# A whole-model kernel on one core: both P.V calls of a head pair in one stretch, rope and low parts at other steps

## The chip, the cores and the metric

The kernel runs on one core of one Trainium2 chip. The metric is device time in microseconds (us), from the runtime's own measurement; the median of three runs is given. The profile is of one further execution, taken by the hardware profiler.

## The reference, cut to what matters

The input is a sequence of 512 tokens of width 1024. A first block of two layers, then a second block of one layer, run in float32. Each layer of the first block is a gated feed-forward part, a mixer and another feed-forward part:

```python
h = rmsnorm(x, mix_norm[l])
proj = h @ w_in[l]                      # pooled 256, then q, k, v of 768 each
y_pool = multiscale_pool(v_pool, pool_w[l], pool_scale[l])
q, k = apply_partial_rope(q, cos, sin), apply_partial_rope(k, cos, sin)
y_attn = dilated_mixture_attention(q, k, v)     # 12 heads of 64
x = x + concatenate([y_pool, y_attn]) @ w_out[l]
```

The attention mixes three dilated windows; in effect it is a softmax over 512 keys with a bias by distance. The change lies in the two mixers of the first block.

## The kernel before

Activations are held transposed: 8 tiles of 128 channels by 512 tokens. Weights come as a stream of units, each 1024 by 128. GpSimd splits each unit into a high and a low part (`wh` by a first pass, line 643, then `wl` by a subtraction, line 648), and TensorE multiplies in three passes, `wh` by `xh`, `wh` by `xl`, `wl` by `xh` (lines 684 to 686, `split_product`). A unit has 8 blocks of three such matmuls. GpSimd has two slots for units; it starts on the next unit when TensorE has finished with the one two back.

The mixer, `mixer1`, is written once per engine: for TensorE (line 816), ScalarE (line 1372) and VectorE (line 1820). The order of work is written out by hand, engine by engine, and held together by semaphores; each engine goes through its queue in order. The heads go in six pairs, `j` from 0 to 5 (`PAIRS`), and each pair in eight steps, `s` from 0 to 7; `g = 8 * j + s`. A step is one head of the pair (`s % 2`) and one tile of 128 queries (`s // 2`).

In step `g` TensorE issues: the score pair (`scores`, lines 840 and 841, two matmuls into bank 5 or 2); some blocks of the projections of the next pair (`fill`, `FILL[s]` blocks, 24 in all: the Q unit, the K unit and the V unit, 8 each; in step 0 they stand ahead of the scores, and the last pair has none); and the transpositions of the exponentials of two steps back (`turn(g - 2)`, line 856). P.V is `values(h)`, line 871: 16 matmuls of 128 by 64 weights for one half of the queries of both heads; half calls `2 * j` and `2 * j + 1` belong to pair `j`. Before, `values(2 * j)` stands in step 6 of pair `j` and `values(2 * j + 1)` in step 2 of the next pair. `value_turn` (line 849) turns the values in step 1, `reciprocal_rows` (line 880) turns the softmax's reciprocals in step 3, and `pooled_map` (line 889) is done twice in the last pair, in steps 1 and 4. In the last pair a few blocks of the output projection (`out_blocks`) stand in for fills in steps 0 and 1.

VectorE takes the minimum of each score tile (line 1913) and does the rope of the next pair's queries and keys out of the projections' banks (`rope`: one multiplication by the cosine, line 1834, four by the sine, line 1837, one addition, line 1842), the low parts of queries and keys (`low_q`, line 1851; `low_k`, line 1857), normalisation (`normalise`, line 1895) and the low part of the output (`low_output`, line 1899). ScalarE copies the turned tiles out of PSUM (`copy_turn`, line 1381), takes exponentials (line 1407), makes the high parts (`high_q`, line 1363; `high_k`, line 1369, in step 6, part 0 ahead of the exponential and part 1 behind it), copies the values (line 1413) and the P.V numerators (`numerators`, line 1392).

What waits for what, around the change:

- `scores` of step 0 waits for the next pair's `low_q` and for `low_k` part 0, that of step 1 also for `low_k` part 1.
- `low_k` waits for `high_k`, `high_k` for the keys' rope.
- `copy_turn` waits for the transpositions and for the P.V call two before.
- `reciprocal_rows` waits for ScalarE's copy of the values (same bank), the second `pooled_map` for VectorE's `pool_low` (line 1885) of the first, and that for ScalarE's scaling of the first (line 1426).

Of the kernel before, what the change touches and what calls it, by code (L numbers as in the profile page):

```python
# [51 lines left out]
PAIRS = 6  # L52
# [6 lines left out]


SQUARE_BANK = 4
FILL = (4, 4, 4, 4, 2, 2, 2, 2)
OUT_EARLY = {0: (2, 3), 1: (4,)}

NKV = 2
# [24 lines left out]
def down_bank(m):  # L90
# [37 lines left out]
               low_q=(13, 27, 47),  # L128
               keys=15,
               gv=(15, 19, 24, 28),  # L130
               values=17,
# [88 lines left out]
def build(nc, d):  # L220

    ctx = ExitStack()
    with ctx:
# [454 lines left out]
        def _(pe):  # L678
# [137 lines left out]
            def mixer1(l):  # L816
# [87 lines left out]
                for j in range(PAIRS):  # L904
                    work = [(n, k) for n in range(3) for k in range(KT)] if j < PAIRS - 1 else []
                    for s in range(8):
                        g = 8 * j + s
                        if (s == 0 or g == 1) and work:
                            fill(j, work, FILL[s])
                        scores(g)  # L910
                        if s > 0 and g != 1 and work:
                            fill(j, work, FILL[s])
                        if j == PAIRS - 1 and s in OUT_EARLY:
                            out_blocks(0, OUT_EARLY[s], s == 0)
                        if s == 1:
                            value_turn(j)
                        if g == 2:
                            pe.wait_ge(proj_read, l * U_PROJ + 5)
                        if g >= 2:
                            turn(g - 2)  # L920
                        if s == 2 and j > 0:
                            values(2 * j - 1)
                        if s == 3 and j > 0:
                            reciprocal_rows(j - 1)
                        if s == 6:
                            values(2 * j)
                        if j == PAIRS - 1 and s in (1, 4):
                            pooled_map(s // 4)
# [397 lines left out]
        def _(act):  # L1326
# [45 lines left out]
            def mixer1(l):  # L1372
                high_q(l * PAIRS, 0)
                high_k(l * PAIRS, 0, 0)
                high_k(l * PAIRS, 0, 1)

                def copy_turn(g):
                    h, a, i = g // 4, g % 2, (g // 2) % 2
                    act.wait_ge(tr_done, l * STEPS + (g + 4))
                    act.wait_ge(pv_done, l * HALVES + (h + 1))  # L1380
                    nc.scalar.activation(turned(h)[:, 4 * a:4 * a + 4, P * i:P * (i + 1)],
                                         B[(3, 4)[g % 2]][:, :].rearrange("p (k n) -> p k n", k=NQ), ACT.Copy)\
                        .then_inc(pte_done, 1)

                def spread_reciprocals(j):
                    act.wait_ge(rec_done, l * PAIRS + (j + 1))
                    nc.scalar.activation(recb[:, :, :], srec[:, :].rearrange("p (c a) -> p c a", a=1)
                                         .to_broadcast([P, 8, HD]), ACT.Copy).then_inc(rb_done, 1)

                def numerators(j):  # L1390
                    act.wait_ge(pv_done, l * HALVES + (2 * j + 4))
                    nc.scalar.activation(on[:, :], B[7][:, :], ACT.Copy).then_inc(num_done, 1)

                def high_output(j):
                    act.wait_ge(on_done, l * PAIRS + (j + 3))
                    nc.scalar.activation(mh1[:, 2 + j, :], on[:, :], ACT.Copy).then_inc(mh_done, 1)

                for j in range(PAIRS):
                    e, more = j % 2, j < PAIRS - 1
                    for s in range(8):  # L1400
                        g = 8 * j + s
                        if g >= 2:
                            copy_turn(g - 2)
                        if s == 6 and more:
                            high_k(l * PAIRS + (j + 1), 1 - e, 0)
                        act.wait_ge(t_done, l * STEPS + (g + 3))
                        nc.scalar.activation(sc[:, g % 3, :], sc[:, g % 3, :], ACT.Exp, bias=smin[:, s:s + 1],
                                             scale=-1.0, accum_out=sden[:, e, s:s + 1]).then_inc(exp_done, 1)
                        if s == 1 and j > 0:
                            spread_reciprocals(j - 1)  # L1410
                        if s == 2:
                            act.wait_ge(vt_done, l * PAIRS + (j + 1))
                            nc.scalar.activation(vtok[:, e, :, :], B[6][:, :].rearrange("p (k n) -> p k n", k=NQ),
                                                 ACT.Copy).then_inc(vtok_done, 1)
                        if s == 3 and j > 0:
                            numerators(j - 1)
                        if s == 4 and more:
                            high_q(l * PAIRS + (j + 1), 1 - e)
                        if s == (5 if more else 6) and j > 0:
                            high_output(j - 1)  # L1420
                        if s == 6 and more:
                            high_k(l * PAIRS + (j + 1), 1 - e, 1)
                        if s in (2, 5) and not more:
                            t = s // 5
                            act.wait_ge(poolmm_done, l * 2 + (t + 1))
                            nc.scalar.activation(mh1[:, t, :], B[1][:, :], ACT.Identity,
                                                 scale=poolscale[:, l, t:t + 1]).then_inc(mh_done, 1)
                copy_turn(STEPS - 2)
                copy_turn(STEPS - 1)
                spread_reciprocals(PAIRS - 1)  # L1430
                numerators(PAIRS - 1)
                high_output(PAIRS - 1)

# [247 lines left out]
        def _(dve):  # L1681
# [138 lines left out]
            def mixer1(l):  # L1820
# [25 lines left out]
                def low_q(pair, e):  # L1846

                    dve.wait_ge(qk_hi, pair * 6 + 2)
                    for a in range(2):
                        r, o = slice(HD * a, HD * (a + 1)), slice(HD * (1 - a), HD * (2 - a))  # L1850
                        V.scalar_tensor_tensor(qs[o, e, a, :], qk[r, 0, :], -SCALE, qs[r, e, a, :].bitcast(F32),
                                               ALU.mult, ALU.subtract).then_inc(qk_lo, 1)
# [49 lines left out]
                for j in range(PAIRS):  # L1902
                    e, more = j % 2, j < PAIRS - 1
                    pair, u = l * PAIRS + (j + 1), u0 + (5 + j * 3)
                    slot = (1 + j) % 2
                    for s in range(8):
                        g = 8 * j + s
                        dve.wait_ge(s_done, l * STEPS + (g + 1))
                        dve.wait_ge(tr_done, l * STEPS + (g + 1))
                        dve.nop().then_inc(dve_turn, 1)  # L1910
                        off = 384 - P * (s // 2)

                        V.tensor_tensor_reduce(sc[:, g % 3, :], B[(5, 2)[g % 2]][:, :], band[:, off:off + T], 1.0,  # L1913
                                               3.0e38, ALU.add, ALU.min, smin[:, s:s + 1]).then_inc(t_done, 1)
                        if s == 0:
                            v_out(l * PAIRS + j, u0 + (2 + j * 3 if j == 0 else 4 + j * 3), B[6 if j == 0 else j % 2])
                        if j == 0 and s < 2:
                            pool_out(s)
                        if s == 1 and j > 0:
                            reciprocals(j - 1)  # L1920
                        if s == 4 and j > 0:
                            normalise(j - 1)
                        if s in (2, 3) and more:
                            rope(pair, 0, u, B[slot], s - 2)
                        if s in (4, 5) and more:
                            rope(pair, 1, u + 1, B[1 - slot], s - 4)
                        if s == 6 and more:
                            low_q(pair, 1 - e)
                            low_k(pair, 1 - e, 0)
                        if s == 7 and more:  # L1930
                            low_k(pair, 1 - e, 1)
                        if s in (3, 6) and not more:
                            pool_low(s // 6)
                        if s == 7 and j > 0:
                            low_output(j - 1, j if more else 7)
                reciprocals(PAIRS - 1)
                normalise(PAIRS - 1)
                low_output(PAIRS - 1, 8)
# [523 lines left out]
```

## Time and profile before

| | |
|---|---|
| median of three runs | 2534.15 us (2533.71 to 2534.66) |
| profiled execution, its own time | 2537.26 us |
| its span, first to last instruction | 2535.4 us |
| mean granted TensorE clock | 0.995 of full speed |
| TensorE matmul busy | 2518.0 us (99%) |
| VectorE, ScalarE, GpSimd busy | 52%, 22%, 60% |

Busy time is the union of the instructions' spans on an engine. Matmuls are pipelined, so the spans of neighbours overlap; the distance from one start to the next is what an instruction costs its queue. The mixers of the two layers lie at about 370 to 565 and 1320 to 1515 us of the span.

### The profile page before, as it was taken

To read this page: it belongs to the slowest core of one execution; us is meant where nothing else is said; L and a number is where in the kernel's file an instruction comes from. 1 tells how busy PE (TensorE), PEld (TensorE's weight loads), DVE (VectorE), ACT (ScalarE), POOL (GpSimd) and SP (SyncE) were. 2 spreads that over 40 slices of the span, in tenths; PEclk is the share of its full clock that TensorE was granted. 3 is DMA by queue.
4 is the path that set the end of the run, shared out by engine and by line. 5 is a ranking of instruction groups with operands and counts; after the bars stand their busy time and mean duration, and the time that the engine had idled before them with its cause. 6 is when DMAs were issued, how large, how long until landed. Compare 5 with 4: busy or idle time off the path is not lost.

```text
span 2535.4 us, 33139 instructions
## 1 busy us (share of the span) xinstructions
PE 2518.0 (99%) x11989; PEld 2065.4 (81%) x11989; DVE 1326.0 (52%) x1566; ACT 567.1 (22%) x1033; POOL 1517.5 (60%) x858
## 2 busy tenths in 40 slices
PE   9999999999999999999999999999999999999998
PEld 7888888778888888888888778888887877888887
DVE  5555527656555314555227667555327656655512
ACT  2111014662111001110014652111012565111000
POOL 6666666436666666666666436666665323666664
PEclk9999999999999999999999999999999999999999
DMA  5223322113232232232322113233324111223232
GB/s 175 99 92 99 98 93 75 59 41 99 93 99 96 95 100 94 97 99 92 99 92 77 57 43 99 98 116 99 98 93 150 45 49 41 93 99 98 92 100 75
DMA packets 66149, 228.75 MB, mean 90 GB/s; under 512 B 8720, under 2 KB 11408, under 8 KB 65680
## 3 DMA queue, kind: packets, MB, share of 16 engines
q1 hardware_dynamic: 64496, 225.67, 27.3%
q10 hardware_dynamic: 1568, 1.88, 0.2%
q8 instruction: 61, 1.00, 0.2%
q14 instruction: 24, 0.20, 0.0%
HBM read 225.43 MB, written 2.10 MB: 90 GB/s over the span
## 4 chain that ended last, share of the span: by engine, by line
PE 99%; DVE 1%; issue 0%; ACT 0%; DVEq 0%; ACTq 0%
PE bank L684 28%; PE bank L686 28%; PE bank L685 28%; PE bank L712 2%; PE bank L871 2%; PE bank L856 2%; PE bank L718 1%; PE bank L840 1%; PE bank L841 1%; PE bank L1123 1%; PE bank L1108 1%; PE bank L1099 0%; PE bank L1100 0%; PE bank L703 0%; PE bank L1010 0%
## 5 line engine op out<-in xcount | busy, mean ns | idle before, releaser
L648 POOL TENSOR_TENSOR wl<-raw,wh 128x1024 fp32r<-128x1024 f32 x412 | 1035.3, 2513 | 36.4 <-DVE xl L1754 2.0
L643 POOL TENSOR_SCALAR wh<-raw 128x1024 fp32r<-128x1024 f32 x412 | 444.4, 1079 | 962.8 <-PE bank L686 920.0
L684 PE MATMUL bank<-xh,wh 128*128 128x512 f32 x2088 | 815.6, 391 | 0.0
L685 PE MATMUL bank<-xl,wh 128*128 128x512 f32 x2088 | 813.1, 389 | 0.0
L686 PE MATMUL bank<-xh,wl 128*128 128x512 f32 x2088 | 813.0, 389 | 0.0
L686 PEld LDWEIGHTS bank<-xh,wl 128*128 128x128 f32 x2088 | 391.9, 188 | 82.6
L684 PEld LDWEIGHTS bank<-xh,wh 128*128 128x128 f32 x2088 | 392.0, 188 | 81.3 <-issue 0.3
L685 PEld LDWEIGHTS bank<-xl,wh 128*128 128x128 f32 x2088 | 392.0, 188 | 80.4
L684 PE MATMUL bank<-acth,wh 128*128 128x512 f32 (+1 forms) x902 | 346.4, 384 | 0.0
L685 PE MATMUL bank<-actl,wh 128*128 128x512 f32 (+1 forms) x902 | 346.2, 384 | 0.0
L686 PE MATMUL bank<-acth,wl 128*128 128x512 f32 (+1 forms) x902 | 346.2, 384 | 0.0
L1786 DVE TENSOR_TENSOR un<-bank,rstd 128x512 f32<-128x512 f32 x110 | 76.0, 691 | 485.7 <-PE bank L686 485.7
L1796 DVE TENSOR_TENSOR un<-gn,un 128x512 f32<-128x512 f32 x110 | 310.1, 2819 | 0.0
L1356 ACT ACTIVATE gn<-gn 128x512 f32<-128x512 f32 x110 | 69.8, 634 | 981.7 <-DVE gn L1786 981.7
L1759 DVE SCALAR_TENSOR_TENSOR x<-bank,x 128x512 f32<-128x512 f32 x63 | 43.5, 691 | 450.2 <-PE bank L686 447.2
L684 PEld LDWEIGHTS bank<-acth,wh 128*128 128x128 f32 x902 | 169.5, 188 | 33.6
L685 PEld LDWEIGHTS bank<-actl,wh 128*128 128x128 f32 x902 | 169.5, 188 | 33.5
L686 PEld LDWEIGHTS bank<-acth,wl 128*128 128x128 f32 x902 | 169.5, 188 | 33.3
L1795 DVE TENSOR_TENSOR acth<-gn,un 128x512 f32 (+1 forms) x110 | 123.9, 1126 | 0.0
L1348 ACT ACTIVATE xh<-x,gains 128x512 fp32r<-128x512 f32 x48 | 34.7, 724 | 397.9 <-DVE x L1759 397.9
L1913 DVE CUSTOM_DVE_ANT_0 sc<-bank,band 128x512 f32<-128x512 f32 x96 | 66.3, 690 | 86.1 <-PE bank L841 78.9
L1798 DVE TENSOR_TENSOR actl<-un,acth 128x512 f32 (+1 forms) x110 | 86.5, 787 | 12.7
(300 smaller groups left out, 2376.0 us busy)
## 6 DMA issues: line engine op xcount, KB each, us to landing
raw<-in_stream SPq DMA_DIRECT2D x412, 512.0 KB, 3.7
w1k<-in_w1k SPq DMA_DIRECT2D x1, 2048.0 KB, 9.1
x<-in_x SPq DMA_DIRECT2D x3, 512.0 KB, 7.1
w1v_low<-in_w1v SPq DMA_DIRECT2D x1, 1024.0 KB, 6.7
w1v_high<-in_w1v SPq DMA_DIRECT2D x1, 1024.0 KB, 8.7
out_dram<-x SPq DMA_DIRECT2D x4, 256.0 KB, 2.6
out_dram<-x SPq DMA_DIRECT2D x1, 768.0 KB, 3.7
x<-in_x SPq DMA_DIRECT2D x2, 256.0 KB, 5.7
```

Source lines behind the costliest of these rows:

```text
L643: nc.gpsimd.tensor_scalar(wh[:, h, :, :], src, 1.0, 1.0, ALU.mult, ALU.mult)\
L648: nc.gpsimd.tensor_tensor(wl[:, h, :, :], src, wh[:, h, :, :].bitcast(F32), ALU.subtract).then_inc(split_done, 1)
L684: mm = nc.tensor.matmul(bank, wh[:, slot, k, :], rh, start=start, stop=False)
L685: mm = nc.tensor.matmul(bank, wh[:, slot, k, :], rl, start=False, stop=False)
L686: return nc.tensor.matmul(bank, wl[:, slot, k, :], rh, start=False, stop=stop)
L712: nc.tensor.matmul(banks[e][:, :], w[:, e, k, :], xh[:, k, :], start=(k == 0 and w is wh), stop=False)
L1356: nc.scalar.activation(gn[:, e, :], gn[:, e, :], ACT.Silu).then_inc(silu_done, 1)
L1786: V.tensor_tensor(dst[:, e, :], B[2 * e + j][:, :], rstd[:, :], ALU.mult)\
L1795: V.tensor_tensor(h, gn[:, e, :], un[:, e, :], ALU.mult).then_inc(act_part, 1)
L1796: V.tensor_tensor(un[:, e, :], gn[:, e, :], un[:, e, :], ALU.mult).then_inc(act_part, 1)
L1798: V.tensor_tensor(lo, un[:, e, :], h.bitcast(F32), ALU.subtract).then_inc(act_done, 1)
L1913: V.tensor_tensor_reduce(sc[:, g % 3, :], B[(5, 2)[g % 2]][:, :], band[:, off:off + T], 1.0, 3.0e38, ALU.add, ALU.min, smin[:, s:s + 1]).t ...
```

## The change

TensorE: from pair 1 on, both half calls of the pair before stand together in step 2, ahead of that step's transpositions; only the last pair keeps a half call in step 6. `FILL` gives one block less to step 2 and one more to step 4. ScalarE: the queries' high parts go from step 4 to step 2, and the numerators' copy waits for the low part of the output of the pair before. VectorE: the queries' rope is done whole in step 2 (it was in steps 2 and 3), their low parts in step 3 (was 6), and the low part of the output in step 1 of the pair after (was step 7).

```diff
-FILL = (4, 4, 4, 4, 2, 2, 2, 2)
+FILL = (4, 4, 3, 4, 3, 2, 2, 2)
...
+                        if s == 2 and j > 0:
+                            values(2 * j - 2)
+                            values(2 * j - 1)
                         if g >= 2:
                             turn(g - 2)
-                        if s == 2 and j > 0:
-                            values(2 * j - 1)
                         if s == 3 and j > 0:
                             reciprocal_rows(j - 1)
-                        if s == 6:
+                        if s == 6 and j == PAIRS - 1:
                             values(2 * j)
...
                 def numerators(j):
                     act.wait_ge(pv_done, l * HALVES + (2 * j + 4))
+                    if j:
+                        act.wait_ge(ml_done, l * 8 + (j + 1 if j < PAIRS - 1 else 8))
...
-                        if s == 4 and more:
+                        if s == 2 and more:
                             high_q(l * PAIRS + (j + 1), 1 - e)
...
-                        if s in (2, 3) and more:
-                            rope(pair, 0, u, B[slot], s - 2)
+                        if s == 2 and more:
+                            rope(pair, 0, u, B[slot])
                         if s in (4, 5) and more:
                             rope(pair, 1, u + 1, B[1 - slot], s - 4)
+                        if s == 3 and more:
+                            low_q(pair, 1 - e)
                         if s == 6 and more:
-                            low_q(pair, 1 - e)
                             low_k(pair, 1 - e, 0)
...
-                        if s == 7 and j > 0:
-                            low_output(j - 1, j if more else 7)
+                        if s == 1 and j > 1:
+                            low_output(j - 2, j - 1)
+                        if s == 7 and not more:
+                            low_output(j - 1, 7)
```

## Rows read from the trace of the kernel before

**Rows 1.** The page, busy time, share of the span and instructions by engine.

```profile
PE 2518.0 (99%) x11989; PEld 2065.4 (81%) x11989; DVE 1326.0 (52%) x1566; ACT 567.1 (22%) x1033; POOL 1517.5 (60%) x858
```

**Rows 2.** Timeline of TensorE, pair 0, steps 5 and 6: start, us, engine, line, tiles.

```profile
416.10 0.60 PE L856 MATMUL bank<-ident,sc 128*128 128x128 f32 x4
...
417.00 0.40 PE L684 MATMUL bank<-xh,wh 128*128 128x512 f32 x1
...
418.39 0.60 PE L856 MATMUL bank<-ident,sc 128*128 128x128 f32 x4
...
421.37 0.40 PE L684 MATMUL bank<-xh,wh 128*128 128x512 f32 x1
```

**Rows 3.** Timeline of TensorE's weight loads inside one P.V call.

```profile
419.41 0.14 PEld L871 LDWEIGHTS bank<-pt,vtok 128*64 128x64 f32 x2
...
419.62 0.14 PEld L871 LDWEIGHTS bank<-pt,vtok 128*64 128x64 f32 x2
```

**Rows 4.** Timeline of TensorE, the last P.V call of the layer.

```profile
557.23 0.40 PE L686 MATMUL bank<-mh,wl 128*128 128x512 f32 x1
557.62 1.95 PE L871 MATMUL bank<-sq,vtok 128*64 128x256 f32 x16
```

**Rows 5.** Timeline of TensorE, pair 1 step 6 to pair 2 step 1.

```profile
447.16 0.60 PE L856 MATMUL bank<-ident,sc 128*128 128x128 f32 x4
...
451.52 0.60 PE L856 MATMUL bank<-ident,sc 128*128 128x128 f32 x4
...
455.54 0.48 PE L840 MATMUL bank<-ks,qs 128*128 128x512 f32 x1
```

**Rows 6.** Timeline of ScalarE, pair 1, step 6.

```profile
448.29 1.27 ACT L1369 ACTIVATE ks<-qk 64x512 fp32r<-64x512 f32 x2
...
450.42 1.29 ACT L1369 ACTIVATE ks<-qk 64x512 fp32r<-64x512 f32 x2
```

**Rows 7.** Timeline of VectorE, pair 1, step 7.

```profile
451.76 0.69 DVE L1857 TENSOR_TENSOR kl<-qk,ks 64x512 fp32r<-64x512 f32 x1
```

**Rows 8.** Timeline of GpSimd, the split after pair 1's last fill.

```profile
451.88 1.48 POOL L643 TENSOR_SCALAR wh<-raw 128x1024 fp32r<-128x1024 f32 x1 [6.65 <-PE bank L686]
453.45 2.71 POOL L648 TENSOR_TENSOR wl<-raw,wh 128x1024 fp32r<-128x1024 f32 x1
```

**Rows 9.** Timeline of VectorE, the second layer, rope of its first pair.

```profile
1343.02 0.70 DVE L1837 TENSOR_TENSOR ropet<-bank,sinr 32x512 f32<-32x512 f32 x1
1343.87 1.69 DVE L1842 TENSOR_TENSOR qk<-ropet 128x512 f32<-128x512 f32 x1 [0.15 <-DVE ropet L1837]
```

**Rows 10.** Timeline of GpSimd, the same stretch.

```profile
1341.48 1.05 POOL L643 TENSOR_SCALAR wh<-raw 128x1024 fp32r<-128x1024 f32 x1 [1.91 <-PE bank L686]
1342.61 2.40 POOL L648 TENSOR_TENSOR wl<-raw,wh 128x1024 fp32r<-128x1024 f32 x1
```

**Rows 11.** Timeline of TensorE, pair 4 step 7 and pair 5 step 1.

```profile
537.82 0.60 PE L856 MATMUL bank<-ident,sc 128*128 128x128 f32 x4
...
540.47 0.48 PE L840 MATMUL bank<-ks,qs 128*128 128x512 f32 x1
```

**Rows 12.** Timeline of TensorE, pair 5, steps 2 to 4.

```profile
543.92 0.60 PE L856 MATMUL bank<-ident,sc 128*128 128x128 f32 x4
...
546.90 0.60 PE L856 MATMUL bank<-ident,sc 128*128 128x128 f32 x4
...
548.24 0.60 PE L856 MATMUL bank<-ident,sc 128*128 128x128 f32 x4
548.79 1.10 PE L889 MATMUL bank<-padded,poolw 128*128 128x512 f32 x2
```

**Rows 13.** Timeline of VectorE, pair 5, step 3.

```profile
547.90 0.75 DVE L1885 SCALAR_TENSOR_TENSOR ml<-bank,poolscale,mh 128x512 fp32r<-128x512 f32 x1
```

**Rows 14.** Timeline of ScalarE, pair 5, step 2.

```profile
545.76 0.58 ACT L1413 ACTIVATE vtok<-bank 128x512 f32<-128x512 f32 x1
546.24 0.69 ACT L1426 ACTIVATE mh<-bank,poolscale 128x512 fp32r<-128x512 f32 x1
```

## Prediction

> **What bounds the kernel now.** The page comes first: TensorE is busy for 99% of the span [rows 1], so time changes only where TensorE's own queue gets shorter or where it is made to wait. Next the timeline of TensorE in the first block's mixer, where the reader is to see that each instruction starts as the one before lets it: a step without P.V goes from its four transpositions to the next step's first fill matmul in 417.00 - 416.10 = 0.90 us [rows 2]. The other engines' rows are read for one thing only, how late each operand of TensorE becomes ready. I write T(s) and S(s) for the transpositions (of the scores two steps back) and the score pair issued in step s of a pair, and count pairs from 0 to 5; there are two layers, with the same pattern.
>
> **What is removed: entries into and exits from P.V.** A call of `values` costs, with its surroundings, (421.37 - 418.39) - (417.00 - 416.10) = 2.98 - 0.90 = 2.08 us [rows 2]. Inside a call its two-head groups start 419.62 - 419.41 = 0.21 to 0.22 us apart [rows 3]; eight are 1.73 us. So about 0.35 us of a call is entry and exit, and a call that follows directly on another costs 1.73 us. Ten calls do so now (pairs 1 to 5, two layers): 3.5 us. The stretch is also entered from a fill matmul and no longer from a transposition. The only such entry in the trace takes 557.62 - 557.23 = 0.39 us [rows 4], but it sits at a wait for a copy; the lower bound is the plain matmul distance, about 0.23 us, so 0.15 us per stretch is unknown. I take the middle: 0.42 us for each of ten, 4.2 us saved, bounds 3.5 and 5.0.
>
> **What is moved at no cost.** Fill counts still sum to 24 blocks; the K unit now ends in the first block of step 4 and the V unit still in step 7. The queries' rope is six VectorE operations in step 2, of 0.7 us each [rows 9], behind that step's minimum: my estimate is that it ends 6 us after S(2); it lies beside three fill blocks (2.1 us) and the double P.V (3.8 us), behind which T(2) starts at about 6.4. ScalarE comes to `high_q` another 2.4 us later, after copy, exponential and value copy [rows 12, 14]. `low_output` goes to step 1, whose fills cover it; the new wait of `numerators` is for that subtraction, two steps earlier. DMA issues do not change. If this cover were gone, the first thing late would be the exponential of step 3, which TensorE wants two steps later.
>
> **Where a wait appears: the keys' last low part.** Step 6 loses its P.V, so T(6) to T(7) shrinks from 451.52 - 447.16 = 4.36 us [rows 5] to 0.90 and two fill blocks, 418.39 - 417.00 = 1.39, together 2.29 us [rows 2]. What hangs on T(6) doesn't shrink: ScalarE's copy, then `high_k` part 0 at 448.29 - 447.16 = +1.13, exponential, `high_k` part 1 at +3.26 [rows 6], and `low_k` part 1 at 451.76 - 447.16 = +4.60 [rows 7]. All times here are from T(6). S(1) of the next pair waits for that `low_k`. TensorE now wants S(1) at 455.54 - 447.16 - 2.07 = +6.31 [rows 5]; `low_k` of 0.69 us [rows 7] and about 0.14 us to TensorE (548.65 to 548.79, [rows 12, 13]) would give +5.43. Alone that is hidden, with 0.9 us to spare.
>
> But GpSimd's split moves too, since its unit ends at T(7). It begins 451.88 - 451.52 = 0.36 us after T(7) [rows 5, 8]: was +4.72, becomes +2.65. Its first pass lasts 1.05 [rows 10] to 1.48 us, its subtraction starts 0.09 us later [rows 8]. Before, `low_k` part 1 began 0.12 us ahead of the first pass and escaped [rows 7, 8]. Now the subtraction runs from about +4.1 to +6.5 (2.40 us, [rows 10]), and `low_k` part 1, ready at +4.60, falls into it. What that does to a VectorE operation with two SBUF inputs: the rope's addition at 1343.87 began inside a subtraction that ended at 1345.01 and itself ended at 1345.56, having taken 1.69 us in place of 0.69 [rows 9, 10]. So `low_k` ends 0.55 us after the subtraction, at +7.05, and S(1) starts at +7.19: 0.88 us of waiting. Bounds: first pass 1.05 us gives 0.6; first pass 1.48 and a subtraction of 2.71 [rows 8] give 1.3. Four pairs per layer (0 to 1, up to 3 to 4): 3.5 us per layer.
>
> The Trainium skill, page "SBUF — State Buffer", section "SBUF: two separate sides", says that VectorE and GpSimd share a port pair as an exclusive lock and that the loser is fully blocked. The trace agrees, with the 1.69 us above [rows 9]; if the blocked operation ran its whole 0.69 us only after the lock, each of these waits would be 0.14 us longer.
>
> Into the last pair there are no fills, so less lies between: S(0) follows T(7) at once, at +2.65, but waits for `low_k` part 0, which follows `high_k` part 0 (+1.13, 1.28 us, then 0.04 and 0.69 and 0.14) and releases it at +3.27, 0.62 us late. S(1) would then be due 540.47 - 537.82 = 2.65 us after T(7) [rows 11], at +4.94, and comes at +7.19. Both together are 2.25 us per layer (bounds 1.9 and 2.7).
>
> **A second wait: the pooled map in the last pair.** T(2) now comes after the double P.V, and without fills steps 3 and 4 are short. From T(2) TensorE reaches the pooled map's second matmul after 0.90 [rows 2] + (548.24 - 546.90) + (548.79 - 548.24) = 2.79 us [rows 12]. The map waits for `pool_low` of the first half, which waits for ScalarE's scaling, which in ScalarE's order stands behind copy, exponential and the value copy and starts 546.24 - 543.92 = 2.32 us after T(2) [rows 12, 14]. It ends at +3.01, `pool_low` takes 0.75 us [rows 13], and with 0.04 and 0.14 us between engines the map starts at about +3.94. That is 1.15 us late, taken as 1.1; bounds 0.8 and 1.3 for a ScalarE that is 0.3 us quicker or 0.2 slower. The reciprocals' rows wait in front of it, for the value copy: that ends 2.42 us after T(2) [rows 14], they could go at 1.35 and go at 2.56. This 1.2 us is the same time, not a second one (the bit that the map waits already now is in its 0.55). All later exponentials then come in time.
>
> **Sum.** Saved 4.2; waits 2 x (4 x 0.88 + 2.25 + 1.1) = 13.7; net 9.5 us slower. Against the profiled execution, 2537.3 us (span 2535.4 and 1.9 around it), that is 2546.8; that execution lies 3.1 us above the median 2534.15, so I forecast 2543.7 us. With all bounds on either side: 10.0 - 5.0 = 5 us and 18.5 - 3.5 = 15 us, 2539 to 2549. A change of 0.2% (5 us) is about what can be told from none here.
>
> **Rivals.** (a) `low_k` part 1 escapes the subtraction, because ScalarE's chain runs a little earlier or GpSimd starts later (0.5 us decides). For it: the whole wait hangs on that overlap. Against: +4.60 and +0.36 repeat in each pair of the trace. Waits left: 2 x (0.62 + 1.1) = 3.4, net -0.8 us: 2533.4.
> (b) Faster: ScalarE and VectorE keep up everywhere, and a stretch saves its full 0.50 us: -5.0 us, 2529.1, at the edge of what can be told. It needs T(6)'s followers to be released some 2 us earlier than in rows 6, for instance if exponential and `high_k` were not queued behind the copy. It decides if no wait of over 0.1 us is seen at S(0), S(1) and the map.
> (c) The joined stretch saves nothing: the second call pays its entry again. Nothing in rows 3 shows such a pause, but two calls in a row are not in the trace. Then only the waits remain: +13.7 us, 2547.9.
>
> **Chances.** Forecast 0.67, (a) 0.20, (b) 0.06, (c) 0.07. The range reaches down to (a) and up to the forecast's upper bound: 2533.0 to 2549.0. Forecast and (c) are slower by over 0.2%, except 0.01 at the forecast's lowest edge; (a) is no difference; (b) lies at the limit and is split, 0.04 faster and 0.02 not: slower 0.73, same 0.23, faster 0.04.
>
> **What would show it.** Right: in the changed trace one P.V group of 32 matmuls in steps 2 of pairs 1 to 5; a gap of about 0.9 us before S(1) of pairs 1 to 4, and about 2.2 us in all before S(0) and S(1) of pair 5, VectorE's key subtraction stretched to some 2.4 us beside a GpSimd subtraction; 1.1 us before the reciprocals' rows or the map in pair 5. Wrong: key subtractions of 0.69 us and S(1) on time (a), or a pause of 0.3 us in the middle of the 32 matmuls (c). What could upset the forecast most is the order of two events 0.2 us apart: if another queue shifts GpSimd's start by half a microsecond, eight waits vanish at once.

## The result and the profile after

The changed kernel takes 2550.98 us (median of 6 runs, 2549.09 to 2552.89); the kernel before, run beside it, 2534.62 us (6 runs, 2533.71 to 2536.29). The ratio is 1.0063, 95% interval 1.0052 to 1.0074: slower by 16.4 us. The forecast was 2543.7 us with a range up to 2549.0. The sign held, and so did most places of the waits; the size did not, and one place was missing, pair 0.

The two mixers are best compared by themselves. From pair 0's first score matmul to the layer's last reciprocals' rows the kernel before takes 559.49 - 400.57 = 158.92 us in each layer, the changed one 566.83 - 399.97 = 166.86 us. Both layers together: 317.84 against 333.67 us, 15.8 us more. The rows are of TensorE's timeline, the first two of the kernel before, the second two of the changed kernel:

```profile
400.57 0.39 PE L840 MATMUL bank<-ks,qs 128*128 128x512 f32 x1
...
559.49 0.33 PE L880 MATMUL bank<-ident,recb 128*128 128x128 f32 x1
```

```profile
399.97 0.39 PE L840 MATMUL bank<-ks,qs 128*128 128x512 f32 x1
...
566.83 0.33 PE L880 MATMUL bank<-ident,recb 128*128 128x128 f32 x1
```

Who made TensorE wait, in the changed kernel (us in total, times, longest). Line numbers are up by one to three. The first, third and fourth rows are new against the kernel before; the second and fifth stood there too, the second with 5.5 us. The profile counts only idle time beyond a matmul's modelled end; the waits in the text below go from start to start, less the usual distance, and come out somewhat longer:

```profile
PE bank L840 <- DVE kl L1860: 9.5, 14, 1.4
PE bank L1124 <- ACT ptb L1504: 6.8, 4, 3.3
PE bank L840 <- DVE smin L1916: 3.0, 4, 1.3
PE bank L880 <- ACT vtok L1416: 2.1, 2, 1.1
PE bank L703 <- DVE acth L1948: 2.1, 1, 2.1
```

**Pairs 1 to 3.** TensorE, VectorE and GpSimd in pair 1, against [rows 5, 7, 8]:

```profile
450.13 0.60 PE L856 MATMUL bank<-ident,sc 128*128 128x128 f32 x4
...
452.42 0.60 PE L856 MATMUL bank<-ident,sc 128*128 128x128 f32 x4
...
457.25 0.50 PE L840 MATMUL bank<-ks,qs 128*128 128x512 f32 x1 [0.57 <-DVE kl L1860]
```

```profile
454.71 2.48 DVE L1860 TENSOR_TENSOR kl<-qk,ks 64x512 fp32r<-64x512 f32 x1 [0.86 <-ACT ks L1370]
```

```profile
452.78 1.39 POOL L643 TENSOR_SCALAR wh<-raw 128x1024 fp32r<-128x1024 f32 x1 [3.34 <-PE bank L686]
454.25 2.40 POOL L648 TENSOR_TENSOR wl<-raw,wh 128x1024 fp32r<-128x1024 f32 x1
```

Counted from T(6) at 450.13: T(7) at +2.29, the first pass at +2.65, the subtraction from +4.12 to +6.52, `low_k` part 1 from +4.58 to +7.06, S(1) at +7.12. The prediction had +2.29, +2.65, +4.1 to +6.5, +4.60 to +7.05, +7.19. From T(0) of pair 2 at 456.08 to S(1) are 1.17 us instead of 0.35: 0.82 us of waiting. The held operation ended 0.54 us behind the subtraction; the prediction took 0.55.

**Into the last pair and the reciprocals' rows.** TensorE, pair 4 step 7 to pair 5 step 3, against [rows 11, 12]:

```profile
540.04 0.60 PE L856 MATMUL bank<-ident,sc 128*128 128x128 f32 x4
540.92 0.50 PE L840 MATMUL bank<-ks,qs 128*128 128x512 f32 x1 [0.28 <-DVE kl L1860]
...
542.87 0.60 PE L856 MATMUL bank<-ident,sc 128*128 128x128 f32 x4
544.84 0.50 PE L840 MATMUL bank<-ks,qs 128*128 128x512 f32 x1 [1.37 <-DVE kl L1860]
...
553.09 0.60 PE L856 MATMUL bank<-ident,sc 128*128 128x128 f32 x4
554.75 0.63 PE L880 MATMUL bank<-ident,recb 128*128 128x128 f32 x4 [1.06 <-ACT vtok L1416]
```

S(0) comes 0.88 and S(1) 1.97 us after the transpositions, where 0.35 is usual: 0.53 and 1.61 us. The rows of the reciprocals come 1.66 us after T(3), where 0.44 is usual: 1.22 us.

**Pair 0,** where the prediction missed. VectorE, GpSimd and TensorE:

```profile
412.50 4.09 DVE L1854 SCALAR_TENSOR_TENSOR qs<-qk,qs 64x512 fp32r<-64x512 f32 x2 [0.44 <-ACT qs L1364]
416.62 0.69 DVE L1916 CUSTOM_DVE_ANT_0 sc<-bank,band 128x512 f32<-128x512 f32 x1
...
423.73 2.80 DVE L1860 TENSOR_TENSOR kl<-qk,ks 64x512 fp32r<-64x512 f32 x1 [0.44 <-ACT ks L1370]
```

```profile
412.20 1.05 POOL L643 TENSOR_SCALAR wh<-raw 128x1024 fp32r<-128x1024 f32 x1 [2.64 <-PE bank L686]
413.33 2.72 POOL L648 TENSOR_TENSOR wl<-raw,wh 128x1024 fp32r<-128x1024 f32 x1
```

```profile
415.51 0.60 PE L856 MATMUL bank<-ident,sc 128*128 128x128 f32 x4
417.38 0.50 PE L840 MATMUL bank<-ks,qs 128*128 128x512 f32 x1 [1.27 <-DVE smin L1916]
```

`low_q`, now in step 3, runs into the split that starts when TensorE ends the K unit: 4.09 us for two operations that take 1.4 elsewhere. The minimum of step 4's scores stands behind it in VectorE's queue and starts at 416.62; the score pair of step 6 needs its bank and waits 1.52 us. Everything behind is late: score pair 7 waits 0.46 us, the keys' rope ends later, `low_k` part 0 now also falls into a subtraction (2.80 us), and the next pair's S(0) and S(1) wait 1.28 and 0.53 us. Together 3.8 us per layer.

### The profile page after: what moved, and what is told of

Read it like the earlier page. It is cut to its first block, busy times and chain, and to the rows that moved or that the text cites. A ratio compares the mean times of both kernels' runs of the same rounds, so it can differ in the third digit from the quotient of the medians.

```text
span 2547.8 us, 33149 instructions
## 1 busy us (share of the span) xinstructions
PE 2514.1 (99%) x11989; PEld 2061.3 (81%) x11989; DVE 1341.7 (53%) x1566; ACT 566.3 (22%) x1033; POOL 1515.7 (59%) x858
## 4 chain that ended last, share of the span: by engine, by line
PE 94%; DVE 3%; ACT 2%; issue 1%; DVEq 0%; ACTq 0%
PE bank L684 27%; PE bank L685 27%; PE bank L686 27%; PE bank L712 2%; PE bank L871 2%; PE bank L856 1%; PE bank L718 1%; DVE kl L1860 1%; PE bank L1124 1%; PE bank L840 1%; ACT ks L1370 1%; PE bank L1109 1%; PE bank L841 1%; DVE ropet L1840 1%; PE bank L1100 0%
```

## The experiments

All times are medians beside runs of the kernel before (pooled medians 2534.5 us for e1 to e4, 2534.8 us for the others). "Mixers" is the sum of both layers, measured as above: 317.8 before, 333.7 changed. The lines of the diffs leave out the semaphore calls.

| run | median us | ratio, 95% interval | mixers us |
|---|---|---|---|
| e1_one_input | 2539.5 | 1.0020 (1.0011 to 1.0030) | 322.2 |
| e2_v_late | 2541.8 | 1.0030 (1.0019 to 1.0041) | 325.1 |
| e3_turn_first | 2549.3 | 1.0060 (1.0043 to 1.0077) | 331.5 |
| e4_lowq_pair0 | 2544.5 | 1.0040 (1.0025 to 1.0054) | 327.6 |
| e5_mended | 2530.6 | 0.9984 (0.9975 to 0.9993) | 314.1 |
| e6_pv_alone | 2552.6 | 1.0068 (1.0052 to 1.0083) | 333.5 |
| e7_nosub_after | 2534.1 | 0.9995 (0.9985 to 1.0005) | 317.5 |
| e8_nosub_before | 2535.3 | 1.0000 (0.9990 to 1.0011) | 317.9 |

**e1_one_input.** Changed kernel, low parts from one SBUF operand:

```diff
-V.scalar_tensor_tensor(qs[o, e, a, :], qk[r, 0, :], -SCALE, qs[r, e, a, :].bitcast(F32), ALU.mult, ALU.subtract)
+V.tensor_scalar(qs[o, e, a, :], qk[r, 0, :], -SCALE, 1.0, ALU.mult, ALU.mult)
...
-V.tensor_tensor(kl[r, e, a, :], qk[r, 1, :], ks[r, e, a, :].bitcast(F32), ALU.subtract)
+V.tensor_scalar(kl[r, e, a, :], qk[r, 1, :], 1.0, 1.0, ALU.mult, ALU.mult)
```

> The changed kernel with the low parts of queries and keys written by VectorE operations with one SBUF input (a scaled copy) instead of two; the subtraction of the high part is left out, so low parts are wrong in value. Theory (VectorE's two-input operations are held up while GpSimd runs its split): each low part takes about 0.7 us or less again, the waits of score pairs in pairs 0 to 4 (8.4 us per layer in the changed kernel's trace) fall to at most 0.6 per layer, and only the 1.2 us before the reciprocals' rows stays: the two mixers together about 15 us shorter than in the changed kernel, total near the kernel before, 2534 to 2537. Rival 1 (the waits come from the queue order of ScalarE and VectorE, not from GpSimd): low parts short, but score pairs still wait over 5 us per layer, total over 2545. Rival 2 (a one-input operation is held up as well): low parts still 2 to 3 us long, total as the changed kernel, 2551.

The mixers are 11.5 us shorter than in the changed kernel, where 15 were expected, and not in the expected way. VectorE and GpSimd, pair 1:

```profile
451.31 1.95 DVE L1859 TENSOR_SCALAR kl<-qk 64x512 fp32r<-64x512 f32 x1 [1.13 <-ACT ks L1370]
```

```profile
450.58 2.39 POOL L648 TENSOR_TENSOR wl<-raw,wh 128x1024 fp32r<-128x1024 f32 x1
```

The one-input operation takes 0.42 us elsewhere, and 1.95 us here: it too is held up until the subtraction ends at 452.97, and ends 0.29 us after it, where the two-input form ends about 0.5 us after. Rival 2 was right about the hold, wrong about the time. What was won is this: in pair 0 `low_q` takes 1.62 us in place of 4.09 and that pair is back at 23.3 us, and S(1) of pairs 1 to 4 waits 0.3 us in place of 0.5 to 0.8. Into the last pair S(1) still waits 1.4 us. So this run does not separate the theories; "two inputs" was too narrow a rule.

**e7_nosub_after and e8_nosub_before** do. GpSimd's subtraction covers 4 of each 128 columns for the units split during the pairs; the other columns keep old values:

```diff
-nc.gpsimd.tensor_tensor(wl[:, h, :, :], src, wh[:, h, :, :].bitcast(F32), ALU.subtract)
+nc.gpsimd.tensor_tensor(wl[:, h, :, 0:columns], src[:, :, 0:columns],
+                        wh[:, h, :, 0:columns].bitcast(F32), ALU.subtract)
```

> The changed kernel with GpSimd's subtraction in the split cut to 4 of each 128 columns for the units split during the mixers' pairs, so most of those low weights are stale and the output is wrong; the first pass stays. Theory (VectorE's low parts wait for that subtraction): the keys' low part 1 takes 0.7 us, up to 1.3 where it meets the first pass; no wait of the score pairs of step 1; 0.5 us into the last pair (ScalarE's chain alone) and 1.2 us before the reciprocals' rows remain; each mixer about 159.5 us from first score pair to last reciprocals' rows, against 167.2. Rival (ScalarE's late high parts set the score pairs' waits): low part short, waits of 0.8 us in pairs 1 to 3 still there, mixers over 164 us.

> The kernel before with the same cut of GpSimd's subtraction (output wrong in the same way), as the control: there the low parts met no subtraction on TensorE's path, so every theory expects both mixers unchanged at 159.3 us each and the total at 2534.5 within 2 us. If it were faster, GpSimd had a cost in the kernel before too and the reading of the run beside it would have to be corrected by it.

VectorE and GpSimd in the changed kernel with the cut, pair 3:

```profile
508.00 0.69 DVE L1861 TENSOR_TENSOR kl<-qk,ks 64x512 fp32r<-64x512 f32 x1 [0.86 <-ACT ks L1371]
```

```profile
506.06 1.38 POOL L643 TENSOR_SCALAR wh<-raw 128x1024 fp32r<-128x1024 f32 x1 [6.84 <-PE bank L687]
507.53 0.25 POOL L648 TENSOR_TENSOR wl<-raw,wh 128x32 fp32r<-128x32 f32 x1
```

`low_k` part 1 takes 0.69 us and is in time. In pairs 1 and 2 of both layers another operation of GpSimd, of the pooling, still stretches it (1.47 and 1.73 us), without a wait at S(1). Both mixers are back at 317.5 us, 16.2 less than in the changed kernel; the same cut in the kernel before changes nothing (317.9). Of the waits only 0.5 us at pair 5's S(0) and the reciprocals' 1.2 us are left. ScalarE's chain alone, the rival, is not the cause of the rest.

**e4_lowq_pair0.** Changed kernel, VectorE:

```diff
-if s == 3 and more:
+if s == (3 if j else 6) and more:
     low_q(pair, 1 - e)
```

> The changed kernel with the queries' low parts of pair 0 alone back in step 6. Theory (in pair 0 they run into GpSimd's split of the K unit's successor, take 4.1 us for two and hold up the minimum that the next score pair needs): score pairs 6 and 7 of pair 0 no longer wait (2.0 us per layer), the keys' rope comes earlier and the 1.8 us before the next pair's first two score pairs shrink to 0.8 as in the later pairs: 3 us less per layer, 6 us in all, about 2545. Rival (pair 0 is late for its extra work, the pooled evacuations, not for the low parts): at most 1 us less per layer.

Mixers 6.1 us shorter; no score pair waits for a minimum. VectorE, pair 0:

```profile
418.83 1.41 DVE L1854 SCALAR_TENSOR_TENSOR qs<-qk,qs 64x512 fp32r<-64x512 f32 x2
```

Pair 0, S(0) to the next pair's S(0), falls from 26.61 to 23.33 us, and S(1) then waits 0.82 us, as in the later pairs. This is nearly the whole of the miss.

**e2_v_late.** Changed kernel, TensorE:

```diff
-FILL = (4, 4, 3, 4, 3, 2, 2, 2)
+FILL = (4, 4, 3, 2, 3, 2, 2, 4)
```

> The changed kernel with fill counts 4,4,3,2,3,2,2,4: two blocks go from step 3 to step 7, so that GpSimd's split of the next pair's unit starts 1.4 us later after the transpositions of step 6, and the score pair of step 1 is wanted 1.4 us later. Theory: the key's low part 1 meets at most the first pass, not the subtraction; the 0.8 us waits of pairs 1 to 3 and the 2.1 us into the last pair go, pair 0's query low parts still collide: about 5 us less per layer, total about 2541. Rival (the waits are ScalarE's chain alone): the same gain in time wanted would remove the 0.8 us waits too, but the low part would have been 0.7 us long beside them; here it must be seen to change from some 2.4 us to at most 1.2 us.

VectorE and GpSimd, pair 1:

```profile
454.71 0.88 DVE L1860 TENSOR_TENSOR kl<-qk,ks 64x512 fp32r<-64x512 f32 x1 [0.86 <-ACT ks L1370]
```

```profile
454.00 1.05 POOL L643 TENSOR_SCALAR wh<-raw 128x1024 fp32r<-128x1024 f32 x1 [3.35 <-PE bank L686]
455.14 2.71 POOL L648 TENSOR_TENSOR wl<-raw,wh 128x1024 fp32r<-128x1024 f32 x1
```

0.88 us in place of 2.48, and no wait for a low part of the keys anywhere. Pairs 1 to 3 last 28.38 us each, against 28.77 before and 29.21 in pairs 2 and 3 of the changed kernel. That 28.77 - 28.38 = 0.39 us is what one joined stretch saves. In pair 0 the wait for the minimum grew to 2.86 us, which no theory had, and TensorE ran at the lower clock behind it (see the last section): pair 0 lasts 27.74 us in place of 26.61. So a layer is 4.3 us shorter, and not 5.

**e3_turn_first.** Changed kernel, TensorE, last pair alone:

```diff
-if s == 2 and j > 0:
+if s == 2 and 0 < j < PAIRS - 1:
     values(2 * j - 2)
     values(2 * j - 1)
 if g >= 2:
     turn(g - 2)
+if s == 2 and j == PAIRS - 1:
+    values(2 * j - 2)
+    values(2 * j - 1)
```

> The changed kernel with, in the last pair alone, the transpositions of step 2 ahead of the double P.V instead of behind it. Theory: ScalarE's chain copy, exponential, value copy starts at the end of the first half call, so the 1.2 us wait before the reciprocals' rows goes in both layers and nothing else changes: 2.4 us less than the changed kernel, about 2548.5. Rival (the wait is another, such as the reciprocals' spreading or the pooled map): the wait stays at 1 us or more.

The wait is gone, and the mixers are 2.15 us shorter. TensorE, pair 5:

```profile
553.34 0.60 PE L856 MATMUL bank<-ident,sc 128*128 128x128 f32 x4
553.78 0.60 PE L880 MATMUL bank<-ident,recb 128*128 128x128 f32 x4
```

**e6_pv_alone.** Kernel before, TensorE:

```diff
+if s == 2 and j > 0:
+    values(2 * j - 2)
+    values(2 * j - 1)
 if g >= 2:
     turn(g - 2)
-if s == 2 and j > 0:
-    values(2 * j - 1)
...
-if s == 6:
+if s == 6 and j == PAIRS - 1:
     values(2 * j)
```

> The kernel before with one part of the change: both half calls of P.V in step 2 of the next pair ahead of its transpositions; fills, rope, high and low parts stay where they were. Theory (the later pairs' waits come from the shorter step 6 alone, pair 0's from moving the queries' low parts): pairs 1 to 3 wait 0.8 us for the key's low part 1, pair 0 as well and no more, 2.1 us into the last pair, 1.2 us before the reciprocals' rows, and no score pair waits for a minimum: 6.6 us of waits per layer less 1.95, together 9.3 us slower than before, about 2544. Rival (the moved rope and low parts cause the later waits): those waits absent, total near 2533.

Pair 0 behaves as expected: 23.33 us, no wait for a minimum. The later pairs are worse than expected, and the sum is 15.7 us and not 9.3: S(1) of pairs 2 to 4 waits 1.24 us in place of 0.8, and the way into the last pair costs 3.7 us in the first layer in place of 2.1. There S(0) alone waits 2.1 us for `low_k` part 0, and part of the rest is a lower clock behind that wait (last section). VectorE and GpSimd, pair 1:

```profile
450.44 1.42 DVE L1858 TENSOR_TENSOR kl<-qk,ks 64x512 fp32r<-64x512 f32 x1
...
452.51 2.15 DVE L1858 TENSOR_TENSOR kl<-qk,ks 64x512 fp32r<-64x512 f32 x1
```

```profile
449.82 1.52 POOL L643 TENSOR_SCALAR wh<-raw 128x1024 fp32r<-128x1024 f32 x1 [4.56 <-PE bank L686]
451.42 2.69 POOL L648 TENSOR_TENSOR wl<-raw,wh 128x1024 fp32r<-128x1024 f32 x1
```

With `low_q` still in step 6, `low_k` part 0 comes behind GpSimd's first pass as well and both parts are held. So the rest of the change (fills, rope, high and low parts) helps pairs 1 to 5 and hurts pair 0, and comes out even here: 333.5 against 333.7 us.

**e5_mended.** Changed kernel with the three diffs of e2, e3 and e4 (e3's is not repeated):

```diff
+FILL = (4, 4, 3, 2, 3, 2, 2, 4)
...
+if s == (3 if j else 6) and more:
     low_q(pair, 1 - e)
```

> The changed kernel with three edits together: fill counts 4,4,3,2,3,2,2,4; in the last pair the transpositions of step 2 ahead of the double P.V; pair 0's low parts of the queries in step 6. Theory (the joined P.V stretch is worth 0.39 us each, ten times, and everything else in the changed kernel is waiting that these three edits take away): no wait of over 0.3 us of a score pair or of the reciprocals' rows in either mixer, each mixer 1.9 us shorter than before, total 3.9 us below the kernel before, about 2530.6. Rival (the waits come back elsewhere when one is removed): some new wait of over 0.5 us per layer, total 2532 or more.

Mixers 314.1 us, 3.7 us less than before; total 4.2 us less than before, and no wait of a score pair or of the reciprocals' rows is left. The interval is clear of 1, so it is faster than the kernel before, and by much more than the changed one.

## Why the prediction was wrong

The likeliest case was the right one, and rivals (a), (b) and (c) fell: the overlap was there (e7), waits were there, and the stretch did save. Per layer, in us:

| term | predicted | measured |
|---|---|---|
| saved, five stretches | 2.1 (1.75 to 2.5) | 1.95 (five times e2's 0.39; 1.9 by e5) |
| S(1) after pairs 1 to 3 | 2.6 | 2.5 |
| pair 0 and what follows it | 0.9 | 3.8 |
| into the last pair | 2.25 | 2.14 |
| reciprocals' rows and map | 1.1 | 1.2 (1.1 by e3) |

The measured column gives 9.6 - 1.95 = 7.65 of the 7.9 us that a layer grew; 0.3 us is not accounted for.

**What is removed:** right. A stretch saves 0.39 us against 0.42, inside the bounds of 0.35 and 0.50 and nearer the lower.

**The keys' last low part:** right in place, order and size for pairs 1 to 4, to 0.1 us at each event. Of the Trainium skill's rule ("SBUF — State Buffer", section "SBUF: two separate sides"), the part taken into account was the exclusive lock. The same section lists VectorE's 2-port performance modes beside two SBUF inputs; the 1.95 us of e1's one-input operation fits that, and no run here shows which mode it ran in.

**The second wait:** right. It shows in full before the reciprocals' rows, as the text allowed; e3 removes it.

**What is moved at no cost: this is the step that failed.** It costed rope, `high_q` and `low_output`, but for `low_q` in step 3 it named no operation of GpSimd that could stand beside it, though it had just the rule for it. In pairs 1 to 4 nothing stands there. In pair 0 there is no P.V in step 2, so that step lasts 2.99 us in place of 6.70, and VectorE starts the rope late behind two evacuations of the pooled values, 2.80 us after S(2) in place of 1.54. So `low_q` meets the next split: 2 x (3.8 - 0.9) = 5.8 us that were missing (6.1 by e4), of the 15.8 - 9.5 = 6.3 us. That `low_q` in step 3 is the cause is shown by e4; which of the two reasons would do it alone was not tried. "Four pairs per layer" took pair 0 for one like the others. The range shared the fault, since its bounds were those of the known terms.

## What to carry to other kernels

When work moves on one engine, write down for every VectorE operation whose tensors all lie in SBUF which GpSimd operation runs beside it, before and after, and do it for the first and the last round of a loop by themselves, since they lack work that spaces the others. In these mixers the operations that read a PSUM bank (the rope's multiplications, the minima) kept 0.67 to 0.71 us whether GpSimd worked beside them or not. Giving TensorE less to do between two waits can cost more than the work was worth: ten joined stretches gave back 3.9 us, and the waits that came with the change cost 19. With the work placed otherwise (two fill blocks moved, one order swapped, pair 0's `low_q` kept in place) the gain stands.

## What the hardware showed that was not expected

A long wait of TensorE can be followed by a lower clock. In e2, TensorE stood 2.62 us for the minimum; soon after, its matmuls come 0.43 us apart and the granted clock is 0.50 (1.2 GHz). TensorE's timeline, and the windows before and in that stretch (the clock is the column behind GpSimd's):

```profile
418.12 0.50 PE L840 MATMUL bank<-ks,qs 128*128 128x512 f32 x1 [2.62 <-DVE smin L1916]
...
419.62 0.63 PE L684 MATMUL bank<-xh,wh 128*128 128x512 f32 x1
420.05 0.63 PE L685 MATMUL bank<-xl,wh 128*128 128x512 f32 x1
```

```profile
414.00:418.00 4.00, 1.51 (x9) 1.04 (x7) 3.94 (x5) 1.19 (x3) 3.84 (x3) 1.00 0.03 7
...
419.20:420.40 1.20, 1.20 (x4) 0.98 (x3) 1.14 (x3) 0.20 (x1) 0.00 (x0) 0.50 0.41 154
```

In e6 the wait of 2.1 us before S(0) of pair 5 has the same behind it; TensorE's timeline and the window from there:

```profile
538.38 0.60 PE L856 MATMUL bank<-ident,sc 128*128 128x128 f32 x4
540.83 0.64 PE L840 MATMUL bank<-ks,qs 128*128 128x512 f32 x1 [1.86 <-DVE kl L1858]
```

```profile
540.85:543.80 2.95, 2.95 (x7) 2.31 (x8) 2.89 (x4) 1.08 (x3) 2.17 (x1) 0.53 0.00 0
```

The changed kernel's own waits of 1.5 to 1.6 us are followed by no such stretch: the granted clock is 1.00 from 417.4 to 420.4 and from 544.8 to 547.8.

In the second block the clock also falls in every profile, for spans that differ. The windows hold nearly the same work, of the kernel before and of the changed one:

```profile
2060.00:2115.00 55.00, 48.63 (x365) 39.92 (x365) 38.61 (x97) 40.59 (x100) 6.84 (x4) 0.84 0.07 24
```

```profile
2075.25:2130.25 55.00, 46.95 (x384) 38.44 (x383) 39.11 (x99) 42.68 (x104) 6.84 (x4) 0.94 0.07 24
```

The change does not touch what follows the second mixer, yet that part is 2.85 us shorter in the changed kernel's profile (1024.35 against 1027.2 us). With 0.6 us ahead of the first mixer, this is why the two profiled executions differ by 12.4 us (2537.26 and 2549.67) while their mixers differ by 15.8. The lower clock in the kernel before fits the sign; no run tests it, and the size does not come out by itself, since 55 us at 0.10 more clock would be about 5.5 us (an estimate) and TensorE's waits for ScalarE's `ptb` in the same stretch grew by 1.3. Whole executions fit: of the changed kernel's six, the three with a mean granted clock of 0.998 took 2549.1 to 2550.5 us, the three with 0.996 took 2551.5 to 2552.9.
